# First rows on one queue, weights issued behind them, mixing of the first tile moved later, last output tile split

### What does this kernel compute?

```python
h = rmsnorm(x, g_mix)
u, v, p, q, gate_logits = split(h @ w_in)          # 512 | 512 | 256 | 256 | 3*1024 columns
a = (gelu(u) * (tril(w_s[g]) @ layernorm(gelu(v)) + b_s[g])) @ w_out_a   # chunks of 128 positions
b = (pool_scale * (w_pool[g] of (trailing-window mean of p - p))) @ w_out_b   # windows 2, 4, 8, 16
c = softmax(q k^T / 8) v_mem @ w_out_c             # 256 memory tokens, 4 heads; k, v_mem from rmsnorm(mem)
x = x + (sig(g_a) * a + sig(g_b) * b + sig(g_c) * c) @ w_o
x = x + square(relu(rmsnorm(x, g_ffn) @ w_up)) @ w_down
y = rmsnorm(x, g_final)
```

### Which lines change?

At the start rows 0 to 3 are all loaded by the SyncE queue, the first weight halves (`v`) wait until row 1 has landed, and `pq` and `u` are issued between the row statistics; there are fewer `warm` matmuls. The loads for the setup of the mixing wait for block 4 instead of block 5. Norms and transposes of blocks 4 to 7 are listed between the four `U` calls, without waiting for the setup; the setup and the four `MIX(0, ...)` come later, between the projections of the second tile, with two buffers of their own (`tM`). Blocks 8 to 11 are loaded earlier in the order, and their statistics are taken between the mixings. In the merge two pieces of work change places. At the end, the last block's second column half is computed in two parts of 256, its squares are summed part by part, and its scaling and store are split over two engines and two queues.

```diff
             sl = slot_of[nm]
             s.dma("pool", [(slots[sl][:, :], wpk[CH[nm]])], writes=slot_b[sl], owner=slot_b[sl][0], after=after)
-        def load_halves(expect):
+        def load_halves(expect, after=()):
             nm = order[ld["n"]]
             assert nm == expect, (nm, expect)
             ld["n"] += 1
             sl = slot_of[nm]
             for a in range(2):
                 s.dma("pool", [(slots[sl][:, a * 2048:(a + 1) * 2048], wpk[CH[nm]][:, a * 2048:(a + 1) * 2048])],
-                      writes=[slot_b[sl][a]], owner=slot_b[sl][a])
+                      writes=[slot_b[sl][a]], owner=slot_b[sl][a], after=after)
         def W(nm, k):
             sl = slot_of[nm]
...
         s.dma("act", [(bnd[:, B_ID:B_ID + 128], cb[:, B_ID:B_ID + 128])], writes=[ident_b], owner=ident_b)
         norm_load(0, xrow(0))
         norm_load(1, xrow(1))
-        norm_load(2, xrow(2), queue="pool")
-        norm_load(3, xrow(3), queue="pool")
-        load_halves("v")
-        load_halves("pq")
+        norm_load(2, xrow(2))
+        norm_load(3, xrow(3))
         ACT(tiny[:], onef[0:1, 0:8], AF.Square, [onef_b], [tiny_b])
         for n in range(2):
             bk, bk_b = pb()
...
             return ge if late else ge()
-        def MIX(j, g, ug, ug_b):
+        rr["tm"] = 0
+        def tM():
+            return ring("tm", fW[2:4], fW_b[2:4])
+        def MIX(j, g, ug, ug_b, tmp=tA):
             c0, c1 = hcols(j)
             bk, bk_b = pb()
             for t in range(4):
                 MM(bk[:, t * 128:(t + 1) * 128], vh[:, t, g * 128:(g + 1) * 128], wsT[0][:, g, :], True, True, [vh_b[t], wsT_b[0]], [bk_b])
-            tm, tm_b = tA()
+            tm, tm_b = tmp()
             STT(tm[:].rearrange("p (t i) -> p t i", i=128), bk[:, :].rearrange("p (t i) -> p t i", i=128), gvcol[:, g:g + 1],
                 CC[:, g:g + 1, :].broadcast_to([128, 4, 128]), ALU.mult, ALU.add, [bk_b, CC_b, cst_b], [tm_b])
             TT("pool", apre[:, g, c0:c1], tm[:], ug[:], ALU.mult, [tm_b, ug_b], [apre_b[g][j]])
...
             norm_c(t, gb[:], gb_b)
         vmm, vfin, vout, vpart = V(BT[0])
-        warm(6)
+        warm(4)
+        load_halves("v", after=[xst_b[1]])
         ns = [norm_a([i]) for i in range(4)]
         norm_b(*ns[0])
         norm_b(*ns[1])
         N(0)
         N(1)
-        T(0)
-        warm(5)
-        load_halves("u")
+        load_halves("pq")
+        T(0, "act")
+        warm(2)
         norm_b(*ns[2])
         norm_b(*ns[3])
+        load_halves("u")
         T(1, "act")
-        warm(4)
+        warm(1)
         N(2)
         N(3)
+        T(2, "act")
         vpart(0, 0)
-        T(2, "act")
         vpart(1, 0)
         T(3)
         vpart(2, 0)
         vpart(3, 0)
         load_x(BT[1], queue="pool")
-        s.dma("sp", [(cstt[:], cst)], writes=[cst_b], owner=cst_b, after=[slot_b[0][1]])
-        s.dma("sp", [(bnd[:, B_CUR:B_SC], cb[:, B_CUR:B_SC])], writes=[bnd_b], owner=bnd_b)
-        setup_loads([xst_b[1]])
+        s.dma("sp", [(bnd[:, B_CUR:B_SC], cb[:, B_CUR:B_SC])], writes=[bnd_b], owner=bnd_b, after=[slot_b[0][0]])
+        s.dma("sp", [(cstt[:], cst)], writes=[cst_b], owner=cst_b)
+        setup_loads([xst_b[0]])
         for i in range(4):
             vmm(i)
         for i in range(4):
...
         WIN(0)
         for g in range(4):
             U(0, g, parts=(0,))
-        us, na = [], []
-        for g in range(4):
-            us.append(U(0, g, parts=(1,)))
-            if g:
-                na.append(norm_a([3 + g]))
-        na.append(norm_a([7]))
-        setup_ops(0)
-        for g in range(2):
-            norm_b(*na[g])
+        for t in (4, 5):
+            norm_b(*norm_a([t]))
+        us = [U(0, 0, parts=(1,))]
         N(4)
-        setup_mm()
-        MIX(0, 0, *us[0])
+        us.append(U(0, 1, parts=(1,)))
+        N(5)
         T(4)
-        N(5)
-        norm_b(*na[2])
-        MIX(0, 1, *us[1])
+        norm_b(*norm_a([6]))
+        us.append(U(0, 2, parts=(1,)))
+        us.append(U(0, 3, parts=(1,)))
         N(6)
-        norm_b(*na[3])
-        MIX(0, 2, *us[2])
-        T(5)
-        MIX(0, 3, *us[3])
-        N(7)
+        T(5, "act")
+        norm_b(*norm_a([7]))
         vmm, vfin, vout, vpart = V(BT[1])
         vmm(0)
+        N(7)
+        setup_ops(0)
         T(6)
         P(4)
         vmm(1)
         T(7)
+        load_x(BT[2], queue="pool")
+        load_next("kv")
         P(5)
+        setup_mm()
+        nx = BT[2]
+        na = norm_new(4)
+        MIX(0, 0, *us[0], tmp=tM)
+        vmm(2)
+        MIX(0, 1, *us[1], tmp=tM)
+        P(6)
+        norm_sq(na, 8)
+        MIX(0, 2, *us[2], tmp=tM)
+        vmm(3)
+        norm_sq(na, 9)
+        MIX(0, 3, *us[3], tmp=tM)
+        P(7)
+        norm_sq(na, 10)
         mem_loads()
         wst_load(1)
         s.dma("sp", [(wpf, wpb)], writes=[wpf_b], owner=wpf_b)
         hst = hist_loads()
-        load_x(BT[2], queue="pool")
-        load_next("kv")
-        vmm(2)
-        P(6)
-        vmm(3)
-        P(7)
+        norm_sq(na, 11)
+        vfin()
         Q(1)
-        nx = BT[2]
-        na = norm_a(nx)
-        vfin()
-        norm_b(*na)
         for i in range(4):
             vout(i)
+        norm_b(*na)
+        N(8)
         WIN(1)
+        N(9)
         us = [U(1, 0)]
-        N(nx[0])
+        T(8, "act")
         us.append(U(1, 1))
         MIX(1, 0, *us[0])
-        N(nx[1])
+        N(10)
+        T(9, "act")
         us.append(U(1, 2))
-        T(nx[0], "act")
         MIX(1, 1, *us[1])
-        N(nx[2])
+        N(11)
+        load_x(BT[3])
+        T(10, "act")
         us.append(U(1, 3))
-        T(nx[1], "act")
         MIX(1, 2, *us[2])
-        N(nx[3])
-        load_x(BT[3])
+        T(11, "act")
         MIX(1, 3, *us[3])
         mst = norm_a([100, 101])
         norm_b(*mst)
...
         nx = BT[3]
         P(8)
-        T(10, "act")
         P(9)
-        T(11, "act")
         norm_c(100, gm, gm_b)
         P(10)
         Q(2)
...
         KV()
         load_next("mrg0")
         vmm(3)
+        T(nx[0])
         N(nx[1])
         vfin()
-        T(nx[0], "act")
         S(0, 0)
         for i in range(4):
             vout(i)
...
         fill = {
             (0, 0): lambda: S(2, 0),
-            (0, 1): lambda: S(2, 1),
             (1, 0): lambda: AV(2, 0, tX),
             (1, 1): lambda: AV(2, 1, tX),
+            (0, 1): lambda: S(2, 1),
             (2, 0): lambda: (S(3, 0), SA1(0)),
             (2, 1): lambda: (S(3, 1), SA1(1)),
             (0, 2): lambda: (AV(3, 0, tX), SA2(0), SA2(1)),
...
             if (m, si) == (3, 0):
                 for t in range(8):
                     load_X(t)
-            if (m, si) != (1, 4):
+            if (m, si) not in ((1, 4), (2, 4)):
                 G(m, si)
             if (m, si) in fill:
                 fill[m, si]()
...
                 G(1, 4)
                 SA3(2)
                 SA3(3)
+                G(2, 4)
             B(m, si)
             if (m, si) == (1, 4):
                 load_next()
...
         hT_free = [hT[:, k, 0:2048].bitcast(F32) for k in range(8)]
         def DN(g, t):
+            last = g == 3 and t == NT - 1
+            xt = Xt(t)
+            if last:
+                c = statcols(6)
+                sb_ = s.buf("fs%d" % c)
+                fin_[t] = (c, sb_)
             for n in range(2):
                 w, wb = W("dn%d_%d" % (g, n), 8)
-                bk, bk_b = pb()
-                for k in range(8):
-                    MM(bk[:, :], CR[:, k, t * 128:(t + 1) * 128], w[:, k, :], k == 0, k == 7, crs(t * 128, (t + 1) * 128) + [wb], [bk_b])
-                xs_ = Xt(t)[:, n * 512:(n + 1) * 512]
-                STT(xs_, bk[:, :], stats[:, r2c + t:r2c + t + 1], xs_, ALU.mult, ALU.add, [bk_b, r2_b, X_b[t][n]], [X_b[t][n]])
+                parts = [(0, 256), (256, 512)] if last and n == 1 else [(0, 512)]
+                for a, b in parts:
+                    bk, bk_b = pb()
+                    for k in range(8):
+                        MM(bk[:, 0:b - a], CR[:, k, t * 128:(t + 1) * 128], w[:, k, a:b], k == 0, k == 7, crs(t * 128, (t + 1) * 128) + [wb], [bk_b])
+                    lo, hi = n * 512 + a, n * 512 + b
+                    STT(xt[:, lo:hi], bk[:, 0:b - a], stats[:, r2c + t:r2c + t + 1], xt[:, lo:hi], ALU.mult, ALU.add, [bk_b, r2_b, X_b[t][n]], [X_b[t][n]])
+                    if last:
+                        i = 0 if n == 0 else 1 + a // 256
+                        ACT(jnk[:, lo:hi], xt[:, lo:hi], AF.Square, [X_b[t][n]], [jnk_b, sb_], accum_out=stats[:, c + i:c + i + 1])
+                        if i == 1:
+                            s.op("dve", lambda e: e.tensor_scalar(out=stats[:, c + 3:c + 4], in0=stats[:, c:c + 1], scalar1=stats[:, c + 1:c + 2],
+                                                                  scalar2=EPS * 1024, op0=ALU.add, op1=ALU.add), [sb_], [sb_])
+                if g == 3 and n == 0 and t >= 1:
```

(34 more changed lines are left out.)

### What did one profiled run look like?

One profiled execution on the slowest core, in us unless ns is written; L12 is line 12 of the kernel. 1 busy time (PEld: TensorE's weight loads), 2 busy tenths in 40 slices (PEclk: granted clock), 3 DMA queues, 4 the chain that ended last, 5 costly groups with the idle time before them and its releaser, 6 DMA issues.

```text
span 938.8 us, 15353 instructions; the slowest of 8 cores (935.8 to 938.8 us)
## 1 busy us (share of the span) xinstructions
PE 906.1 (97%) x5142; PEld 464.4 (49%) x5187; DVE 387.6 (41%) x641; ACT 304.2 (32%) x533; POOL 281.8 (30%) x289
## 2 busy tenths in 40 slices
PE   7789999999999999999999999999999999999995
PEld 3455555445555555544455444554445544455442
DVE  4577755233322222247522443224432244322576
ACT  4336866774222222223333001330013300133232
POOL 3153326234333333334433001321013310133243
PEclk9989999999999999999999999999999999999998
DMA  9973369014582220287630504105031050310134
GB/s 180 213 204 106 90 120 170 12 21 72 155 159 46 46 45 1 45 231 139 110 71 1 90 1 69 22 1 90 1 67 24 1 90 1 62 29 1 68 149 166
DMA packets 34634, 74.39 MB, mean 79 GB/s; under 512 B 19950, under 2 KB 20973, under 8 KB 31102
## 3 DMA queue, kind: packets, MB, share of 16 engines
q0 software_dynamic: 7344, 40.90, 24.0%
q1 hardware_dynamic: 27068, 32.48, 11.8%
q10 hardware_dynamic: 146, 0.04, 0.0%
HBM read 94.49 MB, written 10.22 MB: 112 GB/s over the span
## 4 chain that ended last, share of the span: by engine, by line
PE 91%; DMA 4%; ACT 2%; issue 1%; DVE 1%; DVEq 0%; POOL 0%; SPq 0%; POOLq 0%; ACTq 0%
PE bank L352 90%; DMA X<-x 3%; DMA X<-bsx 1%; PE bank L355 1%; ACT L358 1%; DVE X L370 0%; ACT X L358 0%; POOL stats L361 0%; DVEq L128 0%; ACT CR L358 0%; DVE fW L376 0%; SPq L159 0%; ACT hT L374 0%; DVE hT L376 0%; DVE X L376 0%
## 5 line engine op out<-in xcount | busy, mean ns | idle before, releaser
L352 PE MATMUL bank<-hT,slot 128*128 128x436 bf16 (+3 forms) x2472 | 464.7, 347 | 3.0 <-ACT X L358 1.3
L352 PEld LDWEIGHTS bank<-hT,slot 128*128 128x128 bf16 x2480 | 239.1, 98 | 215.2 <-issue 5.2
L352 PE MATMUL bank<-slot,CR 128*128 128x512 bf16 (+1 forms) x1346 | 293.9, 378 | 1.6
L358 ACT ACTIVATE fA<-bank 128x436 f32<-128x436 f32 (+2 forms) x215 | 115.5, 544 | 339.9 <-PE bank L352 317.1
L352 PEld LDWEIGHTS bank<-slot,CR 128*128 128x128 bf16 x1376 | 134.6, 98 | 160.5
L370 DVE SCALAR_TENSOR_TENSOR X<-bank,stats,X 128x512 f32<-128x512 f32 x136 | 102.0, 750 | 119.8 <-PE bank L352 119.8
L358 ACT ACTIVATE fW<-bank 128x436 f32<-128x436 f32 (+2 forms) x103 | 54.8, 534 | 170.8 <-PE bank L352 168.9
L361 POOL TENSOR_TENSOR CR<-fA 128x436 bf16<-128x436 f32 (+1 forms) x69 | 67.6, 981 | 107.5 <-ACT fA L358 103.2
L361 DVE TENSOR_TENSOR CR<-fA 128x436 bf16<-128x436 f32 (+1 forms) x51 | 32.8, 646 | 114.5 <-ACT fA L358 114.5
L361 DVE TENSOR_TENSOR fA<-bank,fA 128x436 f32<-128x436 f32 (+1 forms) x77 | 42.8, 604 | 78.8 <-PE bank L352 75.5
L159 POOL DMA_DIRECT2D slot<-wpk x33 | 18.4, 561 | 168.4 <-PE bank L352 168.4
(11 more groups left out here) (95 smaller groups left out, 479.7 us busy)
## 6 DMA issues: line engine op xcount, KB each, us to landing
slot<-wpk POOLq DMA_DIRECT2D x27, 1024.0 KB, 13.7
X<-x SPq DMA_DIRECT2D x24, 512.0 KB, 9.5
y<-hT SPq DMA_DIRECT2D x17, 512.0 KB, 2.7
X<-x POOLq DMA_DIRECT2D x10, 512.0 KB, 9.4
slot<-wpk POOLq DMA_DIRECT2D x6, 512.0 KB, 18.0
CR<-ck POOLq DMA_DIRECT2D x4, 512.0 KB, 9.9
CR<-cv POOLq DMA_DIRECT2D x4, 512.0 KB, 12.4
CR<-mem SPq DMA_DIRECT2D x2, 512.0 KB, 11.8
```

The source lines that it names most:

```text
L352: s.op("pe", lambda e: e.matmul(out, lhsT=lhsT, rhs=rhs, start=start, stop=stop), R_, W_)
L358: s.op("act", lambda e: e.activation(out=out, in_=in_, func=func, **kw), R_, W_)
```

### How fast was the old version?

| | |
|---|---|
| time, median of 3 runs | 940.2 us (939.88 to 940.32) |
| the profiled execution's own time | 940.52 us |
| its span on the slowest core | 938.8 us (the others from 935.8 us) |
| busy: TensorE / VectorE / ScalarE / GpSimd | 906.1 / 387.6 / 304.2 / 281.8 us |
| TensorE's share of the chain that ended last | 91% |

### What was expected?

TensorE was taken as the bound, busy for 906.1 of 938.8 us. Gains of 6.2 idle, 2.8 clock, 1.0 start and 1.7 end sum to 11.7 us, giving 928.5 us, with 8 in 10 between 923.5 and 934.5 us.

### Did it help?

The kernel needs nearly the same time, 0.41% less.

The changed kernel takes 936.76 us (median of 6 runs, 935.68 to 937.28) against 940.53 us in the same runs: 0.9959 of the time, 95% interval 0.9946 to 0.9971. It is faster by 3.8 us, a third of the 11.7 us that were forecast. The profiled execution took 936.64 us; its slowest core is again core 6, at 935.1 us.

The account below looks back on a forecast made before the run.

Parts of the forecast that it names:

- the hole of the second tile: TensorE, 30 to 50 us: 8.67 us idle as norms wait behind mixing setup and bias load; 6.2 us idle won.
- the start: First row, 7.11 us, lands 1 to 2 us sooner with weights held back; with fewer warm matmuls, 1.0 us won.
- the end: Last bank to last scalings: halved parts, one scaling of 512 and a smaller last store save about 1.7 us.
- the first three terms: Second tile and kernel start: 6.2 us of idle time, 2.8 us of clock and 1.0 us at the start.
- new waits were allowed 2.5 us: Second tile: about 2.5 of the 8.67 us idle stay as short waits for rows and the later setup.
- The clock term: 40 to 60 us: granted clock 0.74 to 0.75 costs some 3.2 us, of which 2.8 us were counted as won.
- The strongest way to a slower kernel: Late weights and rows of blocks 4 to 7, TensorE at half clock at 10 to 20 us; about 943 us; slower 0.03.

### Why the prediction had the direction and missed the size

The forecast was 928.5 us, within 923.5 to 934.5, by four terms: 6.2 us of idle time and 2.8 us of clock in the hole of the second tile, 1.0 us at the start, 1.7 us at the end. Measured were 936.8 us against 940.5 us. On the slowest core's trace, 11.7 us forecast and 3.7 us measured compare so:

| stretch of the slowest core | forecast | measured |
|---|---|---|
| start, to the pooling windows of the first tile | 1.0 | -0.1 (31.7 against 31.6 us) |
| from there to the pooling windows of the second tile | 9.0 | 5.5 (30.8 against 36.3 us) |
| from there to the first attention matmuls | 0 | -3.1 (35.5 against 32.5 us) |
| from there to the end | 1.7 | 1.4 (837.1 against 838.4 us) |

**The hole: right, and the main cause of the gain.** The argument was that VectorE, in program order, held the norms of blocks 4 to 7 behind the setup of the mixing and so behind a bias load that landed at 45.3 us. With the old order from that tile on put back, up to the transposes of block 11, waits of 6.9 us returned between 40 and 51 us on the slowest core and the kernel took 940.2 us against 936.7 us: 3.5 us of the gain hang on that order. In detail the reading was too wide: before the change VectorE made block 4's norm at 42.0 us, ahead of the bias load, and only blocks 5 to 7 stood behind it. At the pooling windows of the second tile the slowest core is 5.4 us ahead of before (62.5 against 67.9 us), and core 4 8.2 us (57.7 against 65.9 us), where the first three terms had 10.0 us.

**The step that failed first: the start was counted as a gain of 1.0 us.** Holding the weight halves until block 1 has landed was said to bring the first row 1 to 2 us sooner, with the weights later. The load it named, of 7.11 us, is that of the second block, which was taken up 0.6 us sooner (8.1 against 8.7 us); the first block was 0.9 us sooner (5.9 against 6.8 us). The first transpose of the slowest core still came at 12.2 us instead of 11.8, because GpSimd, in program order, waited for that block and issued the held weights for 1.3 us before it took the power of the first norm; VectorE waited 1.2 us for it. Block 4 landed only at 36.8 us, so that TensorE waited 2.3 us for it at 41 us and its clock then fell: eight matmuls took 3.5 us instead of 1.9. On cores whose second block lands late the transfer engines were partly idle (0.59 of their time from 10 to 15 us, against 0.99 on a core where it landed early). With blocks 2 and 3 back on the GpSimd queue ahead of weights that wait for nothing, the share was 1.03 or more on all cores, the slowest core fell by 3.4 us and the kernel took 933.6 us instead of 936.7: these transfers, forecast as a gain, cost 3.1 us. The hold alone is not to blame: without it but with all four blocks on the SyncE queue, blocks 2 and 3 came about 4 and 7 us later and the kernel took 940.2 us.

**The step that failed second: one core was taken for all.** The forecast was worked out on one core's trace, and the time is that of the slowest of eight. Before, the spans lay between 935.8 and 938.8 us; after, they spread over 928.3 to 935.1 us. The median core gained 5.6 us, the slowest 4.3 us (means of the executions). Most of the spread goes with the held weights, not with the late wait that is gone: with the first transfers of before and the new second tile the mean spread from fastest to slowest is 2.7 us, with the held weights 6.9 us, with the held weights and the old second tile 4.7 us, in the kernel before 3.8 us. Even the fastest cores fall short of the forecast, since the time is 1.5 to 1.7 us above the longest span: 928.3 us of span stand for about 929.9 us of time.

**The step that failed third: new waits were allowed 2.5 us, in the second tile only.** The wait for block 8, at 61 to 69 us, is 2.3 to 3.1 us on all eight cores. On five of them the granted clock then falls to 0.5, 1.2 GHz, and eight matmuls take 3.0 to 3.4 instead of 1.9 us; the other three, after a wait of 2.3 us that two of the five had too, keep 1.00. The chain is VectorE's order: an eviction, four scalings of `v`, the row statistics, GpSimd's power, the norm. It is not undone by moving the transposes back: with blocks 8 to 11 transposed later the kernel took 939.9 us instead of 936.7, because TensorE then waited 1.7 to 4.9 us for evictions that stood behind the statistics of the late memory rows on ScalarE. Finishing the row statistics ahead of the scalings of `v` would attack the chain itself; it was not tried.

**The end: mechanism right, size about 0.7 us for 1.7.** What follows the last eviction up to the last scaling is 1.7 us shorter (3.4 against 5.1 us), as forecast. But the sum of the partial squares was put ahead of the last eviction on VectorE, which starts 0.9 us later for it, and the smaller store saves nothing: 4.9 us from the last scaling to the end, before 4.8. With the old end put back the kernel took 937.3 us against 936.7, and each core about 0.7 us more from the first attention matmuls on. A further 0.7 us, the rest of the 1.4 us by which that stretch is shorter than before, belongs to the other reorderings behind it; of them the trace shows that one wait of 0.9 us, at 244.5 us in the kernel before, is gone. Those were not run by themselves.

**The clock term brought nothing on the slowest core.** It took the granted clock of whole windows, 0.74 to 0.75, idle time included, for 3.2 us of loss and 2.8 us of gain. Matmul by matmul the half-speed work on the slowest core cost about 2.3 us before (eight matmuls of 3.2 instead of 1.9 us, two sets of transposes and a mixing around them). After the change two dips cost about 1.7 us each, 3.4 us together.

**The strongest way to a slower kernel** was named as late weights and rows on full transfer engines that move the hole. It happened, in part: block 4's rows came late and a smaller hole stands at 41 us. Together with the wait for block 8 that took most of the forecast gain away, without turning the sign.

Open: why the second block lands 2 us later on some cores than on others, on other cores in each execution, and what the fewer warm matmuls do by themselves.

### What carries over to other kernels?

When one late wait is removed, ask what each core waits for next, and look at all cores: the metric takes the worst, and here weights held on a landing made every core's start depend on its own second block. Here, the first two row blocks on one queue and the next two ahead of the weights on the weights' own queue beat weights held on a landing (933.6 against 936.7 us), and both beat rows and weights on two queues without a hold (940.2 us). And wherever an in-order engine gets a short instruction that waits (a transfer held for a landing ahead of a power, a sum of statistics, a square of late rows), look at what TensorE needs from the instructions behind it.

### What did the runs show of the hardware?

- Two queues with work share the transfer engines: the fourth row block was taken up at 10.7 to 12.4 us with the weights held and at 18.4 to 19.0 us with weight halves (512 KB written each) in flight beside it on the other queue.
- Between 11 and 17 us the changed kernel's granted clock is recorded as 1.00 on all cores, yet the first eight transposes take 1.01 us, and 0.61 us on core 6 at 18.8 us. In the kernel before, with more warm matmuls, three of the eight cores had 0.61 us for the first eight already. The record and the durations disagree there, so the start is better read by durations.
